# Own-block stage of a decoder kernel: another order of work within a round, the convolution's output product and the router's product each a round later, input rows queued among the weights, angle tables in two halves

### Which function is being tuned?

```python
h = rms_norm(x, g_mix)
u_conv, q, k, v, qi, ki, wi, gc, ga = split(h @ w_in)
q, k, qi, ki = (apply_rope(t, cos, sin) for t in (q, k, qi, ki))
a, b = split(u_conv); g = a * sigmoid(b)
c = causal_depthwise_conv(g, w_dw, width=31) + b_dw
y_conv = silu(layer_norm(c, ln_g, ln_b)) @ w_conv_out
y_attn = dsa_attention(q, k, v, qi, ki, wi) @ w_attn_out
x = x + (sigmoid(gc) * y_conv + sigmoid(ga) * y_attn) @ w_o
h2 = rms_norm(x, g_ffn)
x = x + hier_moe(h2, ...)        # router: h2 @ [w_rg, w_re]
return rms_norm(x, g_final)
```

### What was edited?

In a round of the own stage, TensorE's list becomes convolution, projection of `j + 5`, first two gates, statistics, the small `weigh` product (split off the projection), output product of block `j - 1`, last two gates, transposes, gated unit of `j + 2`. VectorE ropes right after it has stored the convolution, multiplies the output product by its gate a round later (`gated`), and normalizes at the end of the round; ScalarE does the sigmoids of the gated unit ahead of the square root. `sgc` gets a second buffer, `xt` a fourth, `hTh` gives up its second. The first eight input tiles are loaded on GpSimd's queue between the weights, and `wA` is loaded in round 3. The sine and cosine tables are made for the even blocks in the prologue and for the odd ones after the first gated units. In the tail, the turn and the router product of a block move one iteration later, and the router product moves behind the `w_o` product of another block.

```diff
@@ -219,7 +219,7 @@
         ar = Area(nc, base_end, mid)
-        xt = [ar.take("xt%d" % i, [128, D], F32) for i in range(3)]
+        xt = [ar.take("xt%d" % i, [128, D], F32) for i in range(4)]
         ar = Area(nc, mid, sc_end)
...
@@ -267,14 +265,16 @@
         sumc = sb("sumc", [128, 2, 128], F32)
-        sgc = sb("sgc", [128, 8, 128], F32)
+        sgc = two("sgc", [128, 8, 128], F32)
         mc_s = two("mc_s", [128, 8, 128], BF16)
         sga_s = two("sga_s", [128, 8, 128], BF16)
         ar = Area(nc, late_lo, ar.lo)
         ra = dict(pi=ar.take("posi", [128, NB], I32), pf=ar.take("posf", [128, NB], F32), iv=ar.take("iv", [128, 32], F32),
-                  ang=ar.take("ang", [128, NB, 32], F32), tmp=ar.take("angt", [128, NB, 32], F32),
-                  ki=ar.take("angk", [128, NB, 32], I32), kf=ar.take("angf", [128, NB, 32], F32))
+                  ang=ar.take("ang", [128, NS, 32], F32), tmp=ar.take("angt", [128, NS, 32], F32),
+                  ki=ar.take("angk", [128, NS, 32], I32), kf=ar.take("angf", [128, NS, 32], F32))
+        i32o = ar.take("i32o", [128, 32], F32)
+        wdw = ar.take("wdw", [128, 128], F32)
...
@@ -488,12 +488,13 @@
-            e.wait_ge(d_pos, 32)
-            step(e.tensor_copy(ra["pf"][:], ra["pi"][:]))
-            v.did(e.tensor_tensor(ang[:], ra["pf"][:].unsqueeze(2).to_broadcast([128, NB, 32]),
-                                  ra["iv"][:].unsqueeze(1).to_broadcast([128, NB, 32]), ALU.mult))
+            if k == 0:
+                e.wait_ge(d_pos, 32)
+                step(e.tensor_copy(ra["pf"][:], ra["pi"][:]))
+            v.did(e.tensor_tensor(ang[:], ra["pf"][:, k::2].unsqueeze(2).to_broadcast([128, NS, 32]),
+                                  ra["iv"][:].unsqueeze(1).to_broadcast([128, NS, 32]), ALU.mult))
             for q, shift in enumerate((0.0, float(0.5 * np.pi))):
-                at_least(e, a_sin, q)
+                at_least(e, a_sin, 2 * k + q)
                 v.hold()
...
@@ -533,27 +534,25 @@
+        def ybank(half):
+            return (0, 5)[half]
+        NX = 8
         def load_unit(e, u, rows):
-            at_least(e, a_hb, u - 2)
-            e.dma_start(out=xt[u % 3][:], in_=rows).then_inc(d_x[u % 3], 16)
+            at_least(e, a_hb, u - 3)
+            s_ = (d_hg if u < NX else d_x)[u % 4]
+            e.dma_start(out=xt[u % 4][:], in_=rows).then_inc(s_, 16)
         def x_ready(e, u):
-            e.wait_ge(d_x[u % 3], 16 * (u // 3 + 1))
+            if u < NX:
+                e.wait_ge(d_hg[u % 4], 16 * (u // 4 + 1))
+            else:
+                e.wait_ge(d_x[u % 4], 16 * ((u - NX) // 4 + 1))
         def pool_own(e):
-            e.dma_start(out=ident[:], in_=ident_d).then_inc(d_identb, 16)
-            e.memset(mhalf[:], -0.5).then_inc(p_ms, 1)
-            for k0, k1 in ((0, 2), (2, 8)):
-                e.dma_start(out=wB[:, k0:k1, 0:WU], in_=w_own_v[:, k0:k1, 0:WU]).then_inc(d_wq, 16)
-            for k0 in (0, 4):
-                e.dma_start(out=wB[:, k0:k0 + 4, WU:WGC], in_=w_own_v[:, k0:k0 + 4, WU:WGC]).then_inc(d_wu_, 16)
-            for k0 in (0, 4):
-                e.dma_start(out=wB[:, k0:k0 + 4, WGC:], in_=w_own_v[:, k0:k0 + 4, WGC:]).then_inc(d_wgate, 16)
-            e.dma_start(out=wco[:], in_=wco_d.rearrange("(k p) c -> p k c", p=128)).then_inc(d_wco, 16)
-            e.dma_start(out=wA[:], in_=w_key_v).then_inc(d_wA, 16)
-            for p in range(2):
-                e.memset(gT[p][:, :, 160:164], 0.0)
-            e.memset(ones[:], 1.0).then_inc(p_mem, 1)
             v = Steps(e, p_step)
...
@@ -601,11 +600,34 @@
+            e.dma_start(out=ident[:], in_=ident_d).then_inc(d_identb, 16)
+            e.memset(mhalf[:], -0.5).then_inc(p_ms, 1)
+            for u in range(3):
+                load_unit(e, u, UROWS[u])
+            for k0, k1 in ((0, 2), (2, 8)):
+                e.dma_start(out=wB[:, k0:k1, 0:WU], in_=w_own_v[:, k0:k1, 0:WU]).then_inc(d_wq, 16)
+            load_unit(e, 3, UROWS[3])
+            for p in range(2):
+                e.memset(gT[p][:, :, 160:164], 0.0)
+            e.memset(ones[:], 1.0).then_inc(p_mem, 1)
             scales(0)
+            load_unit(e, 4, UROWS[4])
             scales(1)
-            for s in range(K):
-                if s + 2 <= K:
-                    scales(s + 2)
+            load_unit(e, 5, UROWS[5])
+            for k0 in (0, 4):
+                e.dma_start(out=wB[:, k0:k0 + 4, WU:WGC], in_=w_own_v[:, k0:k0 + 4, WU:WGC]).then_inc(d_wu_, 16)
+            scales(2)
+            load_unit(e, 6, UROWS[6])
+            scales(3)
+            load_unit(e, 7, UROWS[7])
+            for k0 in (0, 4):
+                e.dma_start(out=wB[:, k0:k0 + 4, WGC:], in_=w_own_v[:, k0:k0 + 4, WGC:]).then_inc(d_wgate, 16)
+            e.dma_start(out=wco[:], in_=wco_d.rearrange("(k p) c -> p k c", p=128)).then_inc(d_wco, 16)
+            roped(0)
+            scales(4)
+            roped(1)
+            scales(5)
+            for s in range(2, K):
                 roped(s)
@@ -613,18 +635,15 @@
                     roped(j + K)
+                if j == 3:
+                    e.dma_start(out=wA[:], in_=w_key_v).then_inc(d_wA, 16)
             pool_own.n = v.n
         def sp_own(e):
             e.dma_start(out=gmix[:], in_=gmix_d).then_inc(d_con, 16)
             e.dma_start(out=gffn[:], in_=gffn_d).then_inc(d_con, 16)
-            for s in range(1):
-                for u in US[s]:
-                    load_unit(e, u, UROWS[u])
             e.dma_start(out=ra["pi"][:], in_=pos_full).then_inc(d_pos, 16)
             e.dma_start(out=ra["iv"][:], in_=invf).then_inc(d_pos, 16)
-            for u in US[1]:
-                load_unit(e, u, UROWS[u])
             for t, src in ((wdw, wdw_d), (bdw, bdw_d), (lng, lng_d), (lnb, lnb_d), (i32o, i32_d)):
...
@@ -749,11 +772,11 @@
                 elif i_ == 0:
-                    at_least(e, v_mc, 2 * j - 1)
+                    at_least(e, a_gt, 4 * j - 1)
                 else:
                     at_least(e, a_gt, 4 * j)
-                    e.wait_ge(v_hT, min(US[min(j + K, NS - 1)][-1] + 1, NU))
+                    e.wait_ge(v_hT, US[min(j + K, NS - 1)][-1] + 1)
                 for m in range(4):
@@ -774,12 +797,13 @@
                 for half in range(2):
+                    b = bk[ybank(half)]
                     if half == 0:
-                        e.wait_ge(a_gt, 4 * j + 3)
-                        b = bk[7]
+                        e.wait_ge(v_hT, US[min(j + K + 1, NS - 1)][-1] + 1)
                     else:
-                        e.wait_ge(v_hT, min(US[min(j + K + 1, NS - 1)][-1] + 1, NU))
-                        b = bk[0]
+                        e.wait_ge(v_g, 4 * min(j + 2, NS - 1) + 4)
+                    at_least(e, v_mc, 2 * (j - 1) + half + 1)
                     pyv = b.rearrange("p (a b) -> p a b", a=4)
@@ -792,43 +816,45 @@
                 proj(s)
+                weigh(s)
                 if s:
                     turn_q(s - 1)
             turn_q(K - 1)
             glu(0)
             glu(1)
             for j in range(NS):
+                more = j + K < NS
                 conv(j)
+                if more:
+                    proj(j + K)
                 gate(j, 0)
+                gate(j, 1)
                 stats(j)
-                gate(j, 1)
-                if j + K < NS:
-                    proj(j + K)
+                if more:
+                    weigh(j + K)
+                if j:
+                    out(j - 1)
                 gate(j, 2)
                 gate(j, 3)
-                if j + K < NS:
+                if more:
                     turn_q(j + K)
                 if j + K + 1 < NS:
-                    if j >= 1:
-
-                        e.wait_ge(v_mc, 2 * j)
+                    at_least(e, v_mc, 2 * j - 1)
                     e.wait_ge(a_gt, 4 * j + 4)
                     turns(j + K + 1)
                 if j + 2 < NS:
                     glu(j + 2)
-                if j + K + 1 >= NS and j >= 1:
-                    e.wait_ge(v_mc, 2 * j)
-                out(j)
+            out(NS - 1)
         def act_own(e):
             def norm_in(s):
                 for u in US[s]:
                     x_ready(e, u)
-                    act_square(e, u, xt[u % 3][:])
+                    act_square(e, u, xt[u % 4][:])
             def norm_out(s):
                 for u in US[s]:
-                    act_scale(e, u, xt[u % 3][:])
+                    act_scale(e, u, xt[u % 4][:])
...
@@ -868,7 +894,7 @@
             norm_out(1)
-            act_angles(e)
+            act_angles(e, 0)
             for s in range(K):
@@ -879,6 +905,7 @@
             sig(1)
+            act_angles(e, 1)
             norm_in(K + 1)
@@ -894,6 +921,8 @@
                     keep_q(j + K)
+                if j + 2 < NS:
+                    sig(j + 2)
                 e.wait_ge(v_st, j + 1)
@@ -906,8 +935,6 @@
                 i.then_inc(a_sn, 1)
-                if j + 2 < NS:
```

(100 more changed lines are left out.)

28 lines of the change are left out of this document (9 added, 19 removed).

### What did one profiled run look like?

The page is one execution under the profiler, slowest core; times in us unless marked ns, Lnnn a source line. Parts: engine busy times, 40 slices in busy tenths (PEclk is TensorE's granted clock), DMA queues, the critical chain, the costliest instruction groups (busy, mean ns, idle before and its releaser), DMA issues.

```text
span 1990.9 us, 40913 instructions; the slowest of 8 cores (1982.2 to 1990.9 us)
## 1 busy us (share of the span) xinstructions
PE 1458.7 (73%) x16216; PEld 860.2 (43%) x16216; DVE 1060.8 (53%) x1284; ACT 1060.0 (53%) x1540; POOL 589.1 (30%) x1415
## 2 busy tenths in 40 slices
PE   2357677777765998677777888889745776399995
PEld 1146666666764554122333333444323333255542
DVE  5223332333222654689989999888713444452244
ACT  2124444343333775889899989999732222123322
POOL 3232222222001664443222122223544100233155
PEclk9668888888886998578888989999967777599997
DMA  9942122211112332000000000000049994339555
GB/s 126 167 89 77 46 75 58 74 47 52 49 49 81 115 120 60 29 9 9 9 10 9 7 4 10 9 10 10 7 70 224 240 229 163 77 94 129 93 180 201
DMA packets 127560, 155.21 MB, mean 78 GB/s; under 512 B 46288, under 2 KB 89552, under 8 KB 127376
## 3 DMA queue, kind: packets, MB, share of 16 engines
q0 software_dynamic: 52928, 65.01, 19.5%
q1 hardware_dynamic: 74448, 87.58, 14.8%
HBM read 146.51 MB, written 35.91 MB: 92 GB/s over the span
## 4 chain that ended last, share of the span: by engine, by line
PE 33%; DVE 13%; ACT 10%; issue 8%; POOL 6%; DMA 5%; POOLq 1%; SPq 0%; ACTq 0%; DVEq 0%
DVE s_junk L1315 7%; PE bank L1808 6%; PE bank L1049 6%; PE bank L1168 5%; ACT s_Eb L1243 4%; PE bank L1530 4%; PE bank L1172 3%; DMA s_x1g<-x_d,s_idx 2%; ACT s_Ab L1239 2%; DMA s_sgab<-sga_d 2%; PE bank L760 1%; PE bank L1199 1%; DVE s_stats L1304 1%; DVE s_h2t L1624 1%; ACT s_hb L1576 1%
## 5 line engine op out<-in xcount | busy, mean ns | idle before, releaser
L1315 DVE TENSOR_SCALAR_CACHE_REDUCE s_junk<-s_sc,s_point 128x1280 uint8<-128x1280 f32 (+11 forms) x198 | 500.4, 2577 | 57.1 <-POOL s_point L1390 47.0
L1243 ACT ACTIVATE s_Eb<-bank 128x1024 bf16<-128x1024 f32 x272 | 278.3, 1030 | 55.1 <-PE bank L1172 38.6
L1239 ACT ACTIVATE s_Ab<-bank 128x1024 bf16<-128x1024 f32 (+1 forms) x288 | 277.4, 997 | 7.5 <-PE bank L1160 6.9
L1168 PE MATMUL bank<-s_Mb,s_ident 128*128 128x512 bf16 x544 | 181.0, 417 | 46.8 <-ACT s_Eb L1243 29.4
L1160 PE MATMUL bank<-s_kiT,s_qiTb 64*128 64x512 bf16 (+1 forms) x576 | 122.9, 425 | 57.2 <-ACT s_Ab L1239 35.7
L1388 POOL TENSOR_SCALAR s_flag<-s_cnt,s_Q2tab 128x1 f32<-128x1 f32 x198 | 63.4, 320 | 327.3 <-DVE s_junk L1315 325.8
L724 PE MATMUL bank<-s_hTB,s_wB 128*128 128x160 bf16 x1024 | 111.9, 292 | 60.9 <-DVE s_gT L947 60.2
L724 PEld LDWEIGHTS bank<-s_hTB,s_wB 128*128 128x128 bf16 x1024 | 106.9, 127 | 63.6 <-DVE s_gT L947 62.6
L470 PE MATMUL bank<-s_ident,s_hb 128*128 128x128 bf16 x544 | 48.1, 240 | 116.3 <-ACT s_hb L456 75.2
L1049 PE MATMUL bank<-s_wA,s_hTA 128*128 128x512 bf16 (+1 forms) x768 | 125.7, 321 | 0.0
L1172 PEld LDWEIGHTS bank<-s_qTb,s_KT 64*128 64x128 bf16 x2176 | 65.6, 98 | 132.8 <-issue 132.8
(11 more groups left out here) (265 smaller groups left out, 2635.7 us busy)
## 6 DMA issues: line engine op xcount, KB each, us to landing
s_xt<-x_full SPq DMA_DIRECT2D x48, 512.0 KB, 4.0
s_gsh<-s_gT SPq DMA_DIRECT2D x256, 39.0 KB, 2.0
s_xob<-x_full SPq DMA_DIRECT2D x16, 512.0 KB, 8.9
x_d<-s_x1r SPq DMA_DIRECT2D x16, 512.0 KB, 10.2
s_W<-w_down POOLq DMA_DIRECT2D x16, 512.0 KB
s_wB<-w_own POOLq DMA_DIRECT2D x2, 2048.0 KB, 80.6
sga_d<-s_sga_s SPq DMA_DIRECT2D x16, 256.0 KB, 2.2
mc_d<-s_mc_s SPq DMA_DIRECT2D x16, 256.0 KB, 4.4
```

The source lines that it names most:

```text
L1168: e.matmul(d[:, h, :].rearrange("p (a b) -> p a b", a=4), ident[:], Mb[:, kb, :].unsqueeze(1).to_broadcast([128, 4, 128]), start=True, sto ...
L1239: e.activation(Ab[n % 6][:, :, 0:W], pair(r)[:, :, 0:W], AF.Relu).then_inc(a_ring, 1)
L1243: e.activation(Eb[n % 3][:], pair(r), AF.Exp, scale=ATT_SCALE).then_inc(a_ring, 1)
L1315: e.tensor_scalar(junk[p][:, 0:L], sc[t % 3][:, 0:L], pt[p][:], 0.0, ALU.is_ge, ALU.add, accum_out=cnt[p][:]).then_inc(v_cnt[p], 1)
```

### How fast was the old version?

| what | value |
| --- | --- |
| median of 3 runs | 1995.86 us |
| lowest run | 1995.46 us |
| the profiled execution's own time | 1992.22 us |
| its span (slowest core) | 1990.9 us, cores 1982.2 to 1990.9 |
| granted TensorE clock of the cores, mean | 0.853 to 0.857 |

### Faster or slower?

New time over old: 0.9149, so faster.

The changed kernel takes 1831.14 us (median of 4 runs, 1830.48 to 1832.72) against 1996.95 us (median of 4 runs of before). The ratio is 0.9149, 95% interval 0.9082 to 0.9215. The difference of the medians is 165.8 us, and the measured time lies 9 us under the low end of the predicted range. One of the four executions of before took 2023.4 us and counts in the ratio, which therefore lies under the quotient of the medians (0.917) and has a wide interval.

What follows compares the result with a forecast made beforehand. The prediction took TensorE's list, with the waits inside it, to bound the kernel where the change acts. It summed 1996 - 88 (rounds) - 20 (prologue) - 10 (tail) = 1878 us, range 1840 to 1930 with 8 chances in 10.

Steps and rivals of the forecast that it cites:

- waits of about 7.2 us a round, 5.5 of them removed, 88 us in all: TensorE's list in the 16 rounds: about 7.2 us of every round are waits; removing 5.5 us a round gains 88 us.
- a full round of 33.5 us has 26.3 us of TensorE work: Rounds: TensorE works 26.3 us of a full round's 33.5 us and 17.8 of a short one's 25.0; the rest is waits.
- the sigmoids ahead of the normalization remove the long wait: Gated unit: with its sigmoids put ahead of the normalization, TensorE's wait there of up to 5.7 us should go.
- two gates and the projection cover the statistics' wait for the sums: Rounds: two gates and the projection, put ahead of the statistics, cover the sums; the wait before the statistics was 1.7 us.
- new waits of 1.5 to 2 us a round: Rounds: `weigh` directly behind the statistics, and late statistics in short rounds, should add about 1.5 to 2 us a round.
- 20 us in the prologue: Prologue: interleaving rows with the weights' transfers frees much of TensorE's 61.8 us wait for scaled rows; counted as 20 us.
- 10 us in the tail, as the transfers saturate: Tail: 29.6 us of router waits leave the loop, but DMA engines are saturated at share 1.16; counted as 10 us.
- The way that was held likeliest to end without gain: Rounds: VectorE's longer list holds TensorE, late normalization closes a loop through ScalarE; about 1.5 us a round gained, 1965 us.
- attention and experts do not change: Attention and expert stages: no change in time, so no term in the sum.

### Why was the prediction wrong in size and right in direction?

The measured 165.8 us have one main cause: in the 16 rounds of the own stage TensorE stopped waiting, and the clock that its waits had cost came back. The stage from the first convolution to the first key product fell from 497.6 to 366.7 us, 130.9 us, of which 93.3 us are idle time and 37.7 us are the same 6000 matmuls done faster at a granted clock of 0.95 in place of 0.86.

- **Predicted: waits of about 7.2 us a round, 5.5 of them removed, 88 us in all.** The step that failed is the one before it, "a full round of 33.5 us has 26.3 us of TensorE work": the busy time was taken as fixed, and what the clock would give back was put at nothing. Busy time is not work at one speed. In the kernel before, 32 matmuls of the gated unit took 2.38 us ahead of the long wait and 4.07 us behind it; a full round of 396 matmuls went from 25.0 us busy at a clock of 0.85 to 20.8 us at 1.00. The term was sized at 88 us and measured 130.9, of which 37.7 us are busy time. That the clock follows the waits was shown in the kernel before with nothing of the change, by 16 matmuls without use put into the gated unit's wait in 14 rounds: more work, and still the stage fell from 497.6 to 483.8 us, the clock rose from 0.86 to 0.92, the 32 matmuls behind the wait, 3.76 to 4.45 us before, took 2.38 or 2.39 us in 12 of the 14 rounds, and the kernel took 1983.2 us, ratio 0.9938 (0.9919 to 0.9958). It gave back about 21 of the 37.7 us (351.5 less about 330). The Trainium skill, "TensorE: Matmul & The Clock Gate", Part 1, has it that "the default state is throttled, and activity releases the throttle"; the rounds at 1.00 and 0.85 agree. The missing term's size, 37.7 us, is read from the rows here.
- **The idle time by itself.** It fell by 93.3 us, near the 88, but in part by luck: 7.2 us a round are 115 us, of which 27 were to stay, and the stage held 146.1 us of idle time, of which 52.9 stayed. Both ends were read low by some 30 us. The stretch taken for a full round held 434 matmuls, more than one round's 396; a true full round had 8.2 us of idle time and kept 1.6.
- **Predicted: the sigmoids ahead of the normalization remove the long wait.** True, but not by themselves. With only this undone the kernel took 1914.2 us, ratio to before 0.958 (0.9561 to 0.9598), and the 16 rounds 450.4 us in place of 366.7. With only the output product put back into its own round they took 471.2 us and the kernel 1936.0 us: TensorE then stood 5.9 us before each of 15 such products. ScalarE still loads three function tables in a round, as before; nothing was saved there, only taken out of TensorE's way.
- **Predicted: two gates and the projection cover the statistics' wait for the sums.** True, and worth far more than the 25.7 us, 1.6 us a round, of that wait in the kernel before. Since the silu now runs over into the next round, the square that the sums need comes late; with projection and roping in their old places the statistics waited 73.1 us in all, up to 7.2 us at a time, the 16 rounds took 464.2 us and the kernel 1923.6 us. So each of the three moves, undone alone, puts back 83.7, 104.5 or 97.5 us of the 130.9: none carries the gain by itself, and the wait has to be covered wherever it comes to stand. The forecast for that kernel, 1850 to 1885 us, had missed this wait.
- **Predicted: new waits of 1.5 to 2 us a round.** Right in size: 14.4 us behind the statistics and 10.3 us for the sums in the whole stage, about 1.5 us a round.
- **Predicted: 20 us in the prologue.** Measured 18.1 (first convolution at 124.3 in place of 142.4 us). With the input rows back on SyncE's queue it started at 148.2 us, so their order among the weights is the cause. Interleaving freed more than the sum shows: TensorE's wait for scaled rows fell from 61.8 to 13.5 us, but the waits for the roped queries rose from 9.9 to 32.3 us and the one for the first weights from 9.0 to 18.1 us.
- **Predicted: 10 us in the tail, as the transfers saturate.** Measured 18.1. The step that failed is the reading of a DMA share of 1.16 as a floor: an iteration went from about 11.9 to 10.24 us, and the transfers went along, from 230 GB/s at a share of 1.02 to 241 GB/s at 1.09. With the tail's old order put back the stretch took 243.9 us again. A second wait had been overlooked: besides the 29.6 us for the router, TensorE waited 28.7 us for scaled rows, and both are gone but for 4.3 us. In their place `w_o` waits for `mT`, 2.27 us in each iteration and 51.9 us in all, against 9.9 us before; so idle time fell by only 12.3 us, and busy time by 5.8. What bounds the new loop is a chain through VectorE's fixed list: behind the `w_o` product VectorE waits 1.45 us for ScalarE's scale factor of the new rows, and only then forms the `mT` of the next block.
- **The way that was held likeliest to end without gain**, VectorE's longer list holding TensorE ahead of the gated unit, did not come: no wait of the gated unit is left.
- **Predicted: attention and experts do not change.** Attention took 0.6 us more. The experts took 6.1 us more on the slowest core (259.6 to 265.7), but 1.5 us on the mean of the eight cores (260.2 to 261.7), so most of it is the difference between two cores; where the rest comes from is open.

The changed tail: VectorE's work behind one `w_o` product, and the next two such products (start us, us, and in brackets the idle time before and what ended it). From 1409.61 to 1419.85 is one iteration:

```profile
1406.86 0.16 DVE L1660 RECIPROCAL s_rs<-s_rs 128x1 f32<-128x1 f32 x1 [1.45 <-ACT s_rs L1619]
...
1408.33 1.22 DVE L1648 TENSOR_TENSOR s_mT<-s_x1t,s_mcb 128x1024 bf16<-128x1024 f32 x1
...
1409.61 5.31 PE L1569 MATMUL bank<-s_wo,s_mT 128*128 128x512 bf16 x16 [2.27 <-DVE s_mT L1648]
...
1419.85 5.31 PE L1569 MATMUL bank<-s_wo,s_mT 128*128 128x512 bf16 x16 [2.27 <-DVE s_mT L1648]
```

### What carries over to other kernels?

When waits stand in a TensorE-bound loop, price them twice: the idle time, and the busy time behind them that shrinks to the clock of an undisturbed stretch; take the matmuls' time at a clock of 1.00 as the floor (here 20.8 us a round), not the busy time of the profile (25.0 us). When a slow chain on another engine is moved past a round's end, look for whatever in the next round queues behind it and put that much TensorE work ahead of it; the three moves here (sigmoids ahead of the normalization, output product a round later, projection and roping early) belong together: undoing any one of them gave back 64 to 80% of what all three had gained in the rounds.

### What was not expected of the hardware?

One more tile in a round costs far more than its matmuls. The changed kernel's two rounds with a halo tile (8 transposes more, 0.6 us) took 30.90 and 28.26 us where their neighbours took about 22.5. In the second of them ScalarE scales two tiles ahead of the square, and the statistics wait 2.0 us; VectorE has one more tile to store, and the second turn waits 1.5 us; and the 32 matmuls of the output product behind the first wait took 2.94 us where a neighbour's took 1.95. The round's mean clock is 0.94 and its busy time 23.17 us, not 20.82.

A change of function table cost only the load itself. ScalarE in the changed kernel, a sigmoid, the load and the square root:

```profile
342.50 0.30 ACT L880 ACTIVATE s_sg<-bank 128x160 f32<-128x160 f32 x1 [0.80 <-PE bank L747]
342.82 1.28 ACT L927 ACT_TABLE_LOAD   x1
344.12 0.31 ACT L927 ACTIVATE s_rstd<-s_rstd 128x128 f32<-128x128 f32 x1
```

The Trainium skill, "ScalarE: Activation LUTs", section "What ACT_TABLE_LOAD costs", gives 1.28 us for the load, which the trace shows too, and 1.38 us of drain beside it, which does not appear here: from the sigmoid's end (342.80) to the next function's start are 1.32 us.
